# Tanh GELU of ScalarE in place of the composed one, at the end of an S5 layer on eight cores

**Profile.** How to read it: one execution, slowest core, us unless ns; L and a number is a source line. 1 busy time by engine, 2 the same in 40 slices (tenths; PEclk the granted TensorE clock), 3 DMA queues, 4 the chain that set the end, 5 groups by cost and what they waited for, 6 DMA issues and landing times.

```text
span 2473.2 us, 39025 instructions; the slowest of 8 cores (2460.0 to 2473.2 us)
## 1 busy us (share of the span) xinstructions
PE 2096.9 (85%) x14772; PEld 1138.8 (46%) x14772; DVE 1812.2 (73%) x3258; ACT 1359.5 (55%) x2572; POOL 535.1 (22%) x1205
## 2 busy tenths in 40 slices
PE   3788763668898899999987888897899899999994
PEld 2566522324443344444444665665444344444442
DVE  3566689975344899999995655654435799999996
ACT  3667742254433865666655656554443666665665
POOL 1244320001110231222221232221111222222210
PEclk9888985679999999999997999998999999999996
DMA  9111200136996312330435212115989303302104
GB/s 192 57 52 52 52 5 1 26 56 97 159 119 100 52 17 36 52 51 2 60 48 95 61 52 61 61 35 81 172 120 134 63 1 52 52 13 40 27 1 153
DMA packets 157228, 158.18 MB, mean 64 GB/s; under 512 B 9184, under 2 KB 128368, under 8 KB 157040
## 3 DMA queue, kind: packets, MB, share of 16 engines
q0 software_dynamic: 97296, 101.25, 29.4%
q1 hardware_dynamic: 59744, 54.45, 7.5%
HBM read 228.89 MB, written 28.02 MB: 104 GB/s over the span
## 4 chain that ended last, share of the span: by engine, by line
PE 58%; DVE 23%; ACT 10%; issue 4%; DMA 3%; POOL 1%; DVEq 0%; SPq 0%; POOLq 0%; ACTq 0%
PE bank L487 19%; PE bank L1280 9%; PE bank L506 8%; PE bank L889 5%; PE bank L1041 4%; PE bank L1685 3%; PE bank L1325 3%; DVE s_cc L584 3%; DVE s_x L611 2%; DMA s_x_kt<-kTc 2%; PE bank L334 2%; DVE s_cc L586 2%; ACT s_f_sq L316 1%; DVE s_c_S L1420 1%; DVE s_x_h L342 1%
## 5 line engine op out<-in xcount | busy, mean ns | idle before, releaser
L487 PE MATMUL bank<-s_f_h,s_wup 128*128 128x512 bf16 (+1 forms) x3520 | 640.6, 343 | 16.2 <-DVE s_x L611 13.8
L487 PEld LDWEIGHTS bank<-s_f_h,s_wup 128*128 128x128 bf16 x3520 | 296.4, 98 | 354.7 <-DVE s_x L611 16.3
L553 ACT COPY s_ext<-bank 128x512 f32<-128x512 f32 (+1 forms) x440 | 222.4, 505 | 233.1 <-PE bank L487 233.0
L506 PE MATMUL bank<-s_yb,s_wdn 128*128 128x512 bf16 (+1 forms) x1760 | 332.3, 346 | 18.8 <-ACT s_cc L556 17.0
L556 ACT ACTIVATE s_cc<-bank,s_cb,s_cw 128x512 f32<-128x512 f32 (+1 forms) x440 | 313.8, 715 | 0.0
L584 DVE SCALAR_TENSOR_TENSOR s_cc<-s_ext,s_cw,s_cc 128x512 f32<-128x512 f32 (+1 forms) x440 | 287.2, 653 | 21.0 <-ACT s_cc L556 18.7
L586 DVE SCALAR_TENSOR_TENSOR s_cc<-s_ext,s_cw,s_cc 128x512 f32<-128x512 f32 (+1 forms) x440 | 289.7, 658 | 15.7
L451 POOL COPY s_tail<-s_ext 128x2 f32<-128x2 f32 x352 | 122.9, 349 | 644.8 <-ACT s_ext L553 643.2
L506 PEld LDWEIGHTS bank<-s_yb,s_wdn 128*128 128x128 bf16 x1760 | 149.1, 99 | 193.1 <-ACT s_cc L556 25.4
L611 DVE TENSOR_TENSOR s_x<-s_x,bank 128x512 f32<-128x512 f32 x384 | 233.5, 681 | 0.0
L564 ACT ACTIVATE s_sa<-s_cc 128x512 f32<-128x512 f32 (+1 forms) x220 | 122.4, 556 | 134.1 <-DVE s_cc L586 133.3
(11 more groups left out here) (417 smaller groups left out, 3347.2 us busy)
## 6 DMA issues: line engine op xcount, KB each, us to landing
s_wup<-ffn_up POOLq DMA_DIRECT2D x20, 1024.0 KB, 14.0
s_x_kt<-kTc POOLq DMA_DIRECT2D x32, 512.0 KB, 20.2
s_x_vt<-vc POOLq DMA_DIRECT2D x32, 512.0 KB, 17.3
s_wdn<-ffn_dn POOLq DMA_DIRECT2D x10, 1024.0 KB, 21.4
s_x<-xT SPq DMA_DIRECT2D x8, 1024.0 KB, 25.2
s_wkv<-wkv POOLq DMA_DIRECT2D x8, 1024.0 KB, 19.2
s_c_sl<-st_gla SPq DMA_DIRECT2D x32, 256.0 KB, 2.9
gla_s<-s_c_sl SPq DMA_DIRECT2D x32, 256.0 KB, 2.2
```

The lines of the kernel that those rows point to most:

```text
L487: i = pe(T.matmul(ps[:, :n], f_wup[r][:, k, half, 128 * j:128 * j + 128], f_h[ti][:, k, :], start=(k == 0), stop=(k == KD - 1)))
L506: i = pe(T.matmul(ps[:, :n], f_wdn[r][:, j, 128 * oc:128 * oc + 128], f_yb[si % 2][:, j, :n], start=(j == 0), stop=(j == gs - 1)))
L553: act(A.copy(ev[:, :, 2:L + 2], pv)).then_inc(*ext_ok.done(l, si, j, half))
```

**Starting point.**

- median of 3 runs: 2472.59 us (2471.73 to 2719.95)
- the profiled execution: 2475.0 us; span of its slowest core 2473.2 us
- spans of the 8 cores: 2460.0 to 2473.2 us
- busy: TensorE, VectorE, ScalarE: 2096.9, 1812.2, 1359.5 us (85%, 73%, 55%)
- chain that ended last: PE 58%, DVE 23%, ACT 10%, issue 4%, DMA 3%
- scan and post stage: about 407 to 512 us and 512 to 580 us from the start

**Task.**

```python
    y = (einsum(xr, c_re) - einsum(xi, c_im) + d * ug)
    y = jax.nn.gelu(y.reshape(bsz, L, B_WIDTH))
    y = y * jax.nn.sigmoid(y @ w_glu + b_glu)
    ...
    mixed = concatenate([o_a, o_b], axis=-1) @ p['w_out_ab'][e]
    x = x + mixed
    h = rms_norm(x, p['norm_cross'][l])     # cross attention follows
```

**Patch.** ScalarE's own tanh GELU replaces square, cubic term, sigmoid and product. Groups 0 to 2 are put through it whole (`act_s5_yg`, in place), each after the scan work of ScalarE for the group behind it. Group 3 is done by token tile: once from y straight into the bf16 operand of the GLU product, together with the cast of the other three groups (`act_s5_yg16`), and once in place (`act_s5_yg3`). The gate sigmoid(z) becomes 0.5 (1 + tanh(z/2)): the bias is halved once (`s_gb`), VectorE multiplies by (tanh + 1), and the 0.5 stands in the residual's addition. The operands of tiles ti + 2 are prepared one tile earlier than before. The calls of `functions` load ScalarE's tables: one for the GELU and tanh replaces one for the sigmoid.

```diff
@@ -2324,7 +2324,8 @@
     s_CA = [ar(f"CA{r}", [P, SB, 16, 32], BF16) for r in range(2)]
     s_BD = ar("BD", [P, SB, 4, 128], BF16)
     s_ssm = ar("ssm", [P, 8], F32)
-    s_half = ar("half", [P, 2], F32)
+    hb = ar("half", [P, 6], F32)
+    s_half, s_gb = hb[:, 0:2], hb[:, 2:6]
     if ar.at > h_spot["s5_z"]:
         raise ValueError("the decays run into the block weights")
     s_xst = nc.alloc_sbuf_tensor_at("s_xst", [P, 2, 16], F32, offset=h_spot["s5_z"])
@@ -2903,61 +2904,53 @@
         pool(G.dma_start(out=s_wglu[:], in_=I["s5_wglu"].rearrange("k p n -> p k n"))).then_inc(*ld_s5w.dma("glu"))
         G.dma_start(out=s_wout[:], in_=s5_wd).then_inc(*ld_s5w.dma("all"))
 
-    def act_s5_square(ti):
-        functions(SIGM)
-        s0, n, smp = tl512[ti]
-        if ti >= 2:
-            act.wait_ge(yg_ok.at(ti - 2))
-        act.wait_ge(y_ps.at(3, 3))
-        act.wait_ge(y_ok5.at(3, 3))
-        act(A.activation(s_g[ti % 2][:, :, :n], s_u32[:, :, s0:s0 + n], AF.Square)).then_inc(*g_ok.done(ti, 0))
-
-    def act_s5_sigmoid(ti):
-        n = tl512[ti][1]
-        g = s_g[ti % 2][:, :, :n]
-        act.wait_ge(gc_ok.at(ti))
-        act(A.activation(g, g, AF.Sigmoid, scale=2.0 * math.sqrt(2.0 / math.pi) * 0.044715)).then_inc(*g_ok.done(ti, 1))
-
-    def dve_s5_cubic(ti):
-        s0, n, smp = tl512[ti]
-        g = s_g[ti % 2][:, :, :n]
-        dve.wait_ge(g_ok.at(ti, 0))
-        dve(V.scalar_tensor_tensor(g, g, 1.0 / 0.044715, s_u32[:, :, s0:s0 + n], ALU.add, ALU.mult)).then_inc(*gc_ok.done(ti))
-
-    def dve_s5_gelu(ti):
-        s0, n, smp = tl512[ti]
-        dve.wait_ge(g_ok.at(ti, 1))
-        dve(V.tensor_tensor(s_u32[:, :, s0:s0 + n], s_u32[:, :, s0:s0 + n], s_g[ti % 2][:, :, :n], ALU.mult)).then_inc(*yg_ok.done(ti))
+    GELU = "gelu_apprx_tanh_and_others"
+
+    def act_s5_yg(c):
+
+        act.wait_ge(y_ok5.at("s"))
+        act.wait_ge(y_ok5.at(c, 3))
+        act(A.activation(s_u32[:, c, :], s_u32[:, c, :], AF.Gelu_apprx_tanh)).then_inc(*ye_ok.done(c))
 
     def act_s5_yg16(ti):
         s0, n, smp = tl512[ti]
-        if ti >= 2:
-            act.wait_ge(gl_ps.at(ti - 2, 3))
-        act.wait_ge(yg_ok.at(ti))
-        act(A.copy(s_yg16[ti % 2][:, :, :n], s_u32[:, :, s0:s0 + n])).then_inc(*yg16_ok.done(ti))
+        act.wait_ge(ye_ok.at(2))
+        act.wait_ge(gl_ps.at(ti - 2, 3) if ti >= 2 else y_ps.at(2 + ti, 3))
+        act(A.copy(s_yg16[ti % 2][:, 0:3, :n], s_u32[:, 0:3, s0:s0 + n]))
+        act.wait_ge(y_ok5.at(3, 3))
+        act(A.activation(s_yg16[ti % 2][:, 3, :n], s_u32[:, 3, s0:s0 + n], AF.Gelu_apprx_tanh)).then_inc(*yg16_ok.done(ti))
+
+    def act_s5_yg3(ti):
+        s0, n, smp = tl512[ti]
+        act.wait_ge(yg16_ok.at(ti))
+        act(A.activation(s_u32[:, 3, s0:s0 + n], s_u32[:, 3, s0:s0 + n], AF.Gelu_apprx_tanh)).then_inc(*g_ok.done(ti))
 
     def act_s5_gate(ti, cs):
-        s0, n, smp = tl512[ti]
+
+        n = tl512[ti][1]
         for c in cs:
             q = 4 * ti + c
             if q >= 2:
                 act.wait_ge(on_ok.at((q - 2) // 4, (q - 2) % 4))
             act.wait_ge(gl_ps.at(ti, c))
-            act(A.activation(s_sgl[c % 2][:, :n], bank("s5g", ti, c)[:, :n], AF.Sigmoid, bias=s_ssm[:, 4 + c:5 + c])).then_inc(*sgl_ok.done(ti, c))
+            act.wait_ge(gb_ok.at())
+            act(A.activation(s_sgl[c % 2][:, :n], bank("s5g", ti, c)[:, :n], AF.Tanh, bias=s_gb[:, c:c + 1], scale=0.5)).then_inc(*sgl_ok.done(ti, c))
 
     def dve_s5_gated(ti, cs):
         s0, n, smp = tl512[ti]
         for c in cs:
             if ti >= 2:
                 dve.wait_ge(s5x_ps.at(ti - 2, KD - 1))
+            dve.wait_ge(ye_ok.at(2) if c < 3 else g_ok.at(ti))
             dve.wait_ge(sgl_ok.at(ti, c))
-            dve(V.tensor_tensor(s_on16[ti % 2][:, c, :n], s_u32[:, c, s0:s0 + n], s_sgl[c % 2][:, :n], ALU.mult)).then_inc(*on_ok.done(ti, c))
+            dve(V.scalar_tensor_tensor(s_on16[ti % 2][:, c, :n], s_sgl[c % 2][:, :n], 1.0, s_u32[:, c, s0:s0 + n], ALU.add, ALU.mult)).then_inc(*on_ok.done(ti, c))
 
     def dve_s5_x(ti, ocs=range(KD)):
         s0, n, smp = tl512[ti]
         for oc in ocs:
             dve.wait_ge(s5x_ps.at(ti, oc))
-            dve(V.tensor_tensor(x[:, oc, s0:s0 + n], x[:, oc, s0:s0 + n], bank("s5x", ti, oc)[:, :n], ALU.add)).then_inc(*s5x_ok.done(ti, oc))
+            xc = x[:, oc, s0:s0 + n]
+            dve(V.scalar_tensor_tensor(xc, bank("s5x", ti, oc)[:, :n], 0.5, xc, ALU.mult, ALU.add)).then_inc(*s5x_ok.done(ti, oc))
 
     def pe_s5_post(ti):
         s0, n, smp = tl512[ti]
@@ -2979,6 +2972,8 @@
             m.then_inc(*s5x_ps.done(ti, oc))
 
     zero_ok5 = sg("s5_zero", pool)
+    gb_ok = sg("s5_gb", dve)
+    ye_ok = sg("s5_ye", act)
 
     def pe_s5():
         pe_s5_setup()
@@ -3014,19 +3009,18 @@
             act_s5_X(2 * c + 1)
             if c + 2 < 4:
                 act_s5_u16(c + 2)
-        act_s5_square(0)
-        act_s5_sigmoid(0)
-        act_s5_square(1)
+            if c > 0:
+                functions(GELU)
+                act_s5_yg(c - 1)
         act_s5_yg16(0)
+        act_s5_yg3(0)
+        act_s5_yg16(1)
         for ti in range(NU):
-            if 0 < ti and ti + 1 < NU:
-                act_s5_square(ti + 1)
-            act_s5_gate(ti, (0, 1))
+            act_s5_gate(ti, (0, 1, 2, 3))
             if ti + 1 < NU:
-                act_s5_sigmoid(ti + 1)
-            act_s5_gate(ti, (2, 3))
-            if ti + 1 < NU:
-                act_s5_yg16(ti + 1)
+                act_s5_yg3(ti + 1)
+            if ti + 2 < NU:
+                act_s5_yg16(ti + 2)
             if ti + 2 == NU:
                 act_x_square(0, 0)
         act_x_norm(0, 0)
@@ -3035,6 +3029,8 @@
     def dve_s5():
         dve_s5_setup()
         dve_s5_E()
+        dve.wait_ge(ld_s5.at("ssm"))
+        dve(V.tensor_scalar(s_gb[:], s_ssm[:, 4:8], 0.5, None, ALU.mult)).then_inc(*gb_ok.done())
         dve_s5_rot(0)
         dve_s5_back(0)
         dve_s5_sample_y()
@@ -3047,15 +3043,8 @@
                     dve_s5_rot(i)
                     dve_s5_back(i)
             dve_s5_y(c)
-        dve_s5_cubic(0)
-        dve_s5_gelu(0)
         for ti in range(NU):
-            if ti + 1 < NU:
-                dve_s5_cubic(ti + 1)
-            dve_s5_gated(ti, (0, 1))
-            if ti + 1 < NU:
-                dve_s5_gelu(ti + 1)
-            dve_s5_gated(ti, (2, 3))
+            dve_s5_gated(ti, (0, 1, 2, 3))
             if 1 <= ti < NU - 1:
                 dve_s5_x(ti - 1)
         dve_s5_x(NU - 2, range(4))
```

**After the run.** Run time went down by 0.57%.

The kernel with the change takes 0.9943 times the time of the one before, with a 95% interval of 0.9926 to 0.9959: 14.1 us less (0.0057 x 2472.5; the interval is 10.1 to 18.3). The profiled execution's slowest core has a span of 2455.4 us (before 2473.2).

A forecast was written before the change was run, and what follows sets the result against it. The prediction took the whole-tile handover chain before TensorE's first GLU product as the bound, with TensorE setting the pace from 544 us; 9.9 + 3.1 = 13 us saved gave 2459.5 us, range 2455 to 2466.

The forecast's parts named there:

- Ahead of the first GLU product: End of the S5 part, from y's end to TensorE's first GLU product: start at about 512.2 instead of 522.1, 9.9 us gained.
- Behind the first product: TensorE's 5.0 us of idle after its first GLU product: 3 expected back (3.1 in the sum), ScalarE and VectorE needing less.
- The gates' tanh: Gates after the GLU products: they keep their length and the number of table loads stays; no gain counted.
- The saving is kept: After the S5 stage: everything waits for the residual and the memory's weight loads shift too, so the saving carries through.
- The way to a slower kernel: TensorE's clock stays at 0.50 to the third residual product's end: about 68 us, not 39; 2487 us. Slower by over 2%: 0.01.

**Why the prediction was right, with one term too small.**

**The main cause.** The kernel became 14.1 us faster (ratio 0.9943, interval 0.9926 to 0.9959) because the GELU is one pass of ScalarE instead of five instructions done by turns by ScalarE and VectorE (square, cubic term, sigmoid, product, cast; 10.30 us of work on a tile of 128x2048), for which TensorE waited. With all four channel groups put through that one GELU by token tile, and nothing of it during the scan, the stage from the last scan to the next norm took 58.7 us, against 73.8 before and 56.6 after: 15.1 of 17.2 us. Doing three groups during the scan is the remaining 2.1 us. Within the 15.1 also stand the second tile of look-ahead and the tanh gates, which cost 2.9 and 0.5 us when taken out of the changed kernel one at a time. If these parts add up, the single GELU is some 11.7 us by itself; no run has it alone.

**Ahead of the first GLU product: right.** The gain there was put at 9.9 us, with the start moving from 522.1 to 512.2; the mean of the cores is 9.7 us (23.8 to 14.1). The way from y's end to TensorE is one GELU of 512 elements, estimated at 0.6 us and measured at 0.63, because the cast of the other groups (1.47 us, from 509.26) ran while y's last group was written. With the same instructions but the three whole-group GELUs behind the scan, the product started 7.0 us later.

**Behind the first product: the mechanism right, the size wrong.** The prediction read 5.0 us of idle time of TensorE there and expected "3 back" (3.1 in its sum). That part of the stage fell from 50.0 to 42.5 us, by 7.5 and not 3.1. The term was too small for two reasons. First, all of the idle time went and not three fifths of it: 4.8 us on the mean of the cores, with TensorE busy 10.00 us of 10 and 12.00 of 12 in the stretches after its start. The prediction's own reason, that ScalarE and VectorE would need less time a tile than TensorE, holds (5.30 and 9.57 us of 12 in the second of these stretches) and speaks for all of it. Second, the sum had no term for TensorE's clock. The GLU products of the first two tiles took 8.6 us together instead of 11.2, another 2.6 us. The less TensorE waited between them, the more of them ran at the high clock: 8.6 us without a wait, 8.9 with one of 2.7 us (operands prepared one tile ahead), 11.2 in the kernel before, with 5.0 us on the core shown.

The runs say where this comes from. With the operands prepared one tile ahead instead of two, this part took 45.4 us: the second tile of look-ahead is 2.9 us, and 4.6 us come without it. Look-ahead put on the old five steps made this part longer, 52.2 us on the mean; there the waits grew to 6.0 to 6.8 us by core, and the clock fell in one more product. The clock by itself is 1.9 us, measured on two cores of the kernel before whose clock was held at 1.00 by extra matmuls in TensorE's idle time; there the wait for the second operand took up the rest of what the faster products saved.

**The gates' tanh: hardly in it.** The prediction counted the loads of ScalarE's function tables as unchanged, which they are (59 in either kernel), and gave the gates no gain. With the sigmoid back, and nine more table loads of 1.28 us, the stage was 57.1 us, 0.5 longer. ScalarE's slack covered 11.5 us of loads. The Trainium skill, "ScalarE: Activation LUTs", section "What ACT_TABLE_LOAD costs", gives 1283 ns for a load and some 1380 ns of drain besides, about 2.66 us for every switch. The trace agrees on the load (1283 ns) but not on the switch: the last GELU ends at 512.99 and the first gate starts at 514.31, so a switch took 1.32 us here. The Trainium skill, "ScalarE: Activation LUTs", section "Table sets: the hidden batching unit", advises grouping functions by set; here that saved 0.5 us, as TensorE and not ScalarE set the pace.

**The saving is kept: right.** From the next norm to the start of the last matmul of the second FFN the means are 1871.0 and 1870.2 us. The predicted 2459.5 us stands against 2455.46 to 2457.24 us. The total shows 14.1 us (10.1 to 18.3) and the stage 17.2, within the interval; single cores differ by 11 to 14 us in what follows the stage, in either kernel. That the total came so near the predicted 13 us is in part luck: the stage, which is measured more sharply, gained 4 us more than that.

**The way to a slower kernel did not come.** This rival had TensorE's clock stay at 0.50 up to the third residual product. On the profiled core it averaged 0.77 in 511 to 522 and was 1.00 from 522 on.

**What to carry to other kernels.**

A chain of element-wise steps that goes back and forth between two engines costs its whole length before the first consumer: 10.30 us of work here, with 0.03 to 0.04 us for each change of engine. Count the passes over the tile, and replace the chain by one instruction before reordering it. Look-ahead helps once the producers have time to spare (2.9 us here); with the long chain it moved the wait to what the producers do next (some 2 us lost). An idle gap of TensorE can cost twice, in the wait and in a lower clock of the product behind it, so a sum that closes gaps needs a term for the clock (2.6 us here). Hide per-group work under an earlier stage only if it is finished there: the same instructions behind that stage cost 7.2 us more.

**What the runs showed of the hardware.**

- Nine more table loads of 1283 ns on an engine with slack cost 0.5 us, and a switch there and on to the next function took 1.32 us in all.
- In the kernel before with extra matmuls in TensorE's idle time, the granted clock was 1.00 in the product that followed a gap of 1.06 or 1.13 us (two cores). On the six cores with a gap of 2.27 to 2.64 us it was still 1.00 in the gap and fell to 0.50 some 0.2 to 1.0 us after the product had started, 0.66 on the mean of its first 5 us. In the kernel with one tile of look-ahead it stayed at 1.00 over and behind a gap of 2.67 us. So a gap of some 2.5 us may or may not cost the clock, and the loss can show only behind it.
- A dependent instruction on the other of ScalarE and VectorE started 0.03 to 0.04 us after the end of the one that it waited for (tiles of 128x2048).
- ScalarE's GELU of 2048 elements takes 1.91 us, as its square and its sigmoid did (1.91 us each).
